# The small vectors' transfers around the first norm, in two parts

## The diff under test

ScalarE now issues only the seven transfers of the norms' gains first, which have a semaphore of their own (`norm_rows_in`). It then squares one element of `NHALF`, a tile of constants, waits for x, squares x, makes the high parts of two slots, and issues the other twelve small transfers behind them and ahead of the features' high part. TensorE turns the gains alone ahead of the norm, and the other two tiles of rows between the first two feature blocks of the projection. VectorE makes the low part of one slot ahead of the features and that of the second slot behind them, and copies the columns in two parts.

```diff
--- before.py
+++ after.py
@@ -357,7 +357,7 @@
         matmul_done, scalar_done = sem("matmul_done"), sem("scalar_done")
         vector_done, pool_done = sem("vector_done"), sem("pool_done")
         x_in, mem_in, rows_in, table_in = sem("x_in"), sem("mem_in"), sem("rows_in"), sem("table_in")
-        select_in = sem("select_in")
+        select_in, norm_rows_in = sem("select_in"), sem("norm_rows_in")
         ident_in, moe_out = sem("ident_in"), sem("moe_out")
         gain_in, last_scatter = sem("gain_in"), sem("last_scatter")
         wide_in, poolw_in, out_written = sem("wide_in"), sem("poolw_in"), sem("out_written")
@@ -672,20 +672,27 @@
                     return outs
 
 
-                pe.wait_ge(rows_in, 16 * 19)
+                def vector_columns(part, tiles):
+                    ps = open_bank("cols", part)
+                    at = 0
+                    for i in tiles:
+                        n = (72, 124, 94)[i]
+                        mm = pe.transpose(ps[:, at:at + n], GR[0:n, i, :], ident[0:n, 0:n])
+                        at += n
+                    mm.then_inc(*cpe.mark("filled", "cols", part))
+
                 pe.wait_ge(ident_in, 16)
-                ps = open_bank("cols")
-                at = 0
-                for i, n in enumerate((72, 124, 94)):
-                    mm = pe.transpose(ps[:, at:at + n], GR[0:n, i, :], ident[0:n, 0:n])
-                    at += n
-                mm.then_inc(*cpe.mark("filled", "cols"))
+                pe.wait_ge(norm_rows_in, 16 * 7)
+                vector_columns(0, (0,))
 
 
                 turn_norm(0)
                 pe.wait_ge(*after("ht", 0))
                 for b in range(2):
                     features_out("g", HT, "g", b)
+                    if b == 0:
+                        pe.wait_ge(rows_in, 16 * 12)
+                        vector_columns(1, (1, 2))
                     features_out("a", HT, "a", b)
                 tokens_out("q", HT, 512)
                 tokens_out("k", HT, 512)
@@ -1351,13 +1358,13 @@
             @block.scalar
             def _(act):
 
-                for i, tile in enumerate(ROWS):
+                def vector_rows(i, arrived):
                     at = 0
-                    for name, n in tile:
+                    for name, n in ROWS[i]:
                         src = A[name]
                         if src.shape[-1] == HD:
                             for z in range(2):
-                                act.dma_start(GR[at:at + n, i, z * HD:(z + 1) * HD], src).then_inc(rows_in, 16)
+                                act.dma_start(GR[at:at + n, i, z * HD:(z + 1) * HD], src).then_inc(arrived, 16)
                             at += n
                             continue
                         if len(src.shape) == 1:
@@ -1366,7 +1373,7 @@
                             src = src.rearrange("a b (r p) -> (a b r) p", p=P)
                         else:
                             src = src.rearrange("a (r p) -> (a r) p", p=P)
-                        act.dma_start(GR[at:at + n, i, :], src).then_inc(rows_in, 16)
+                        act.dma_start(GR[at:at + n, i, :], src).then_inc(arrived, 16)
                         at += n
 
                 def do(ins, *name):
@@ -1474,9 +1481,14 @@
                 def two(ps):
                     return ps[:, :].rearrange("p (a b) -> p a b", a=2)
 
+                vector_rows(0, norm_rows_in)
+                act.wait_ge(*after("nhalf"))
+                do(act.activation(SM[:, 15, 0:1], NHALF[:, 0:1], ACT.Square))
                 act.wait_ge(x_in, 32)
                 sumsq(0, X)
                 high(2)
+                vector_rows(1, rows_in)
+                vector_rows(2, rows_in)
                 features_high(0, HT, T1)
                 for b in range(2):
                     act.wait_ge(*after("filled", "g", b))
@@ -2015,14 +2027,18 @@
                 dve.wait_ge(*after("nhalf"))
 
                 rows_norm(0, X)
-                low(2)
-                dve.wait_ge(*after("filled", "cols"))
-                do(dve.tensor_copy(COL[:, :], psum("cols")[:, 0:NCOLS]), "read", "cols")
+                low(1)
+                dve.wait_ge(*after("filled", "cols", 0))
+                do(dve.tensor_copy(COL[:, 0:72], psum("cols", 0)[:, 0:72]), "read", "cols", 0)
                 own()
                 do(dve.tensor_tensor(GFIN, cols("norm_final_g", 0, 8), cols("norm1_2", 0, 8), ALU.mult), "gain_final")
+                turned(0, "norm_mix_g", 0, HT, T1)
+                low(1)
+                dve.wait_ge(*after("filled", "cols", 1))
+                do(dve.tensor_copy(COL[:, 72:NCOLS], psum("cols", 1)[:, 0:NCOLS - 72]), "read", "cols", 1)
+                own()
                 do(dve.tensor_tensor(cols("fx_qnorm_2", 0, LAYERS), cols("fx_qnorm_2", 0, LAYERS),
                                      cols("fx_knorm_2", 0, LAYERS), ALU.mult), "gain_scores")
-                turned(0, "norm_mix_g", 0, HT, T1)
                 dve.wait_ge(*after("u_padded"))
                 taps_done, chunk_done = [0, 0], [0] * 4
 
```

## What the kernel has to compute

```python
def rmsnorm(x, g):
    xf = x.astype(jnp.float32)
    var = jnp.mean(xf * xf, axis=-1, keepdims=True)
    return (xf * lax.rsqrt(var + EPS) * g.astype(jnp.float32)).astype(x.dtype)

def first_block(x, mem, norm_mix_g, w_in, ...):
    h = x
    for l in range(DEPTH):
        y = rmsnorm(h, norm_mix_g[l]) @ w_in[l]
        ...
        c0 = 3 * D_ATT
        conv = conformer_conv(y[..., c0:c0 + D_CONV], y[..., c0 + D_CONV:c0 + 2 * D_CONV],
                              conv_w[l], conv_b[l], conv_ln_g[l], conv_ln_b[l])
        ...
```

## Baseline

| | before |
|---|---|
| median of 3 runs | 1485.74 us |
| fastest and slowest run | 1483.89 and 1492.4 us |
| the profiled execution, its own time | 1483.83 us |
| its span | 1482.0 us |
| PE busy | 1400.0 us, 94% |
| DVE busy | 1089.7 us, 74% |
| ACT busy | 830.9 us, 56% |
| PE on the chain that ended last | 82% |
| DVE on that chain | 14% |

### One profiled run, no edit

The page is one execution under the profiler, slowest core; times in us unless marked ns, Lnnn a source line. Parts: engine busy times, 40 slices in busy tenths (PEclk is TensorE's granted clock), DMA queues, the critical chain, the costliest instruction groups (busy, mean ns, idle before and its releaser), DMA issues.

```text
span 1482.0 us, 21894 instructions
## 1 busy us (share of the span) xinstructions
PE 1400.0 (94%) x8173; PEld 1222.9 (83%) x8173; DVE 1089.7 (74%) x1582; ACT 830.9 (56%) x1145; POOL 56.1 (4%) x60
## 2 busy tenths in 40 slices
PE   4997999999999999999999998988999999999997
PEld 4885587989988987899999997767888888888886
DVE  3889565656557876655555888767898898898986
ACT  3444354543435754453434484435787787787784
POOL 0000000000002130000000013010000000000000
PEclk9998899999999999999999999997999999999998
DMA  7555042555654520455555450117998988988983
GB/s 272 173 169 170 0 143 86 171 192 179 198 182 133 170 73 1 141 169 175 197 177 193 130 171 29 58 43 284 369 334 308 376 313 312 372 322 298 378 320 120
DMA packets 162964, 292.76 MB, mean 198 GB/s; under 512 B 6832, under 2 KB 78924, under 8 KB 162764
## 3 DMA queue, kind: packets, MB, share of 16 engines
q1 hardware_dynamic: 162336, 291.08, 56.8%
q10 hardware_dynamic: 556, 0.67, 0.1%
HBM read 290.69 MB, written 1.05 MB: 197 GB/s over the span
## 4 chain that ended last, share of the span: by engine, by line
PE 82%; DVE 14%; ACT 2%; issue 1%; ACTq 0%; POOL 0%; DVEq 0%; POOLq 0%
PE bank L532 23%; PE bank L534 22%; PE bank L533 22%; DVE weights_split L1869 4%; DVE arena L2050 3%; PE bank L1169 2%; PE bank L990 1%; PE bank L981 1%; PE bank L1242 1%; PE bank L996 1%; PE bank L666 1%; PE bank L646 1%; PE bank L1008 1%; PE bank L1219 1%; DVE arena L2389 1%
## 5 line engine op out<-in xcount | busy, mean ns | idle before, releaser
L1869 DVE TENSOR_TENSOR weights_split<-weights,weights_split 128x1024 fp32r<-128x1024 f32 (+4 forms) x266 | 304.3, 1187 | 179.0 <-ACT weights_split L1395 178.9
L1395 ACT ACTIVATE weights_split<-weights 128x1024 fp32r<-128x1024 f32 (+4 forms) x266 | 258.5, 1022 | 282.1 <-PE bank L534 281.4
L532 PE MATMUL bank<-features_split,weights_split 128*128 128x256 f32 x912 | 262.7, 288 | 13.7 <-DVE weights_split L1869 4.7
L533 PE MATMUL bank<-features_split,weights_split 128*128 128x256 f32 x912 | 260.2, 285 | 0.0
L534 PE MATMUL bank<-features_split,weights_split 128*128 128x256 f32 x912 | 260.1, 285 | 0.0
L532 PE MATMUL bank<-weights_split,features_split 128*128 128x512 f32 (+3 forms) x560 | 217.1, 388 | 8.5 <-DVE features_split L1876 3.6
L534 PE MATMUL bank<-weights_split,features_split 128*128 128x512 f32 (+3 forms) x560 | 213.5, 381 | 0.0
L533 PE MATMUL bank<-weights_split,features_split 128*128 128x512 f32 (+3 forms) x560 | 213.4, 381 | 0.0
L532 PEld LDWEIGHTS bank<-features_split,weights_split 128*128 128x128 f32 x912 | 177.3, 194 | 17.4 <-DVE weights_split L1869 6.2
L533 PEld LDWEIGHTS bank<-features_split,weights_split 128*128 128x128 f32 x912 | 177.3, 194 | 0.5
L534 PEld LDWEIGHTS bank<-features_split,weights_split 128*128 128x128 f32 x912 | 177.2, 194 | 0.0
(11 more groups left out here) (362 smaller groups left out, 2267.0 us busy)
## 6 DMA issues: line engine op xcount, KB each, us to landing
weights<-in_moe_gate_dram SPq DMA_DIRECT2D x26, 1024.0 KB, 6.6
weights<-in_moe_up_dram SPq DMA_DIRECT2D x24, 1024.0 KB, 6.7
weights<-in_moe_down_dram SPq DMA_DIRECT2D x24, 1024.0 KB, 7.3
weights<-in_w_in_dram SPq DMA_DIRECT2D x20, 1024.0 KB, 5.2
weights<-in_w_up_dram SPq DMA_DIRECT2D x16, 1024.0 KB, 5.2
weights<-in_w_down_dram SPq DMA_DIRECT2D x16, 1024.0 KB, 4.9
weights<-in_w_out_dram SPq DMA_DIRECT2D x12, 1024.0 KB, 5.0
weights<-in_ffn_gate_dram SPq DMA_DIRECT2D x11, 1024.0 KB, 5.3
```

The costliest lines, as they stand in the source:

```text
L532: pe.matmul(ps, lhs(0), rhs(0), start=start, stop=False, skip_group_check=shared)
L533: pe.matmul(ps, lhs(0), rhs(1), start=False, stop=False, skip_group_check=shared)
L1395: do(act.activation(split_flat(j)[:, 0, part], raw_flat(j)[:, part], ACT.Copy), "hi", j, b)
L1869: do(dve.tensor_tensor(split_flat(j)[:, 1, part], raw_flat(j)[:, part], split_flat(j)[:, 0, part].bitcast(F32), ALU.subtract), "lo", j)
```

## A guess before measuring

The prediction took a chain through three engines before TensorE's first projection as the bound. That projection, 1.6 us earlier to 0.4 later, and transposes of at most 0.5 us summed to about -0.7 us: 1484.8 us, range 1481.5 to 1488.0.

## On the chip

The kernel needs nearly the same time, 0.33% less.

Over 20 runs each, the changed kernel took 1480.67 us in the median (1474.63 to 1487.44) and the kernel before 1485.76 us (1478.79 to 1492.4). The ratio is 0.9967 with a 95% interval of 0.9952 to 0.9982: about 4.9 us less (1485.76 times 0.0033), between 2.7 and 7.1. The change makes the kernel a little faster; the interval lies clear of 1, and the gain is larger than was forecast.

What follows compares the result with a forecast made beforehand.

Steps and rivals of the forecast that it cites:

- The path: Ahead of TensorE's first projection at 24.61 us: squares begin about 4.5 us earlier, one low part (2.3 us) leaves.
- The second slot's weights: ScalarE's high part of the second slot still ends its wait at 14.67 us and takes 2.0 us, to 16.7.
- The twelve issues: On ScalarE ahead of the features' high part: twelve moved transfers take 4.7 us, ending near 19.4 or 21.4 us.
- The sum: Whole kernel: about -0.7 us, under a tenth of a per cent of 1485.74 us.
- favourable bound: TensorE's first projection begins at 23.0 us instead of 24.61, 1.6 us earlier.
- the two orders of the issues: ScalarE's issues run while the second slot's high part computes (end near 19.4 us) or follow it (near 21.4).
- The transposes moved behind the first feature block: On TensorE: the two moved transposes cost at most 0.5 us; VectorE's wait falls where nothing else is ready.
- Later stages only shift: Behind the start of the kernel, later stages only shift; no further gain or loss was counted there.

## Review

### Why the prediction was wrong

The main cause of the measured gain of 4.9 us (2.7 to 7.1) is that TensorE's first projection begins 4.32 us earlier, at 20.29 us instead of 24.61. Two steps make it. ScalarE squares x ahead of twelve small transfers: with VectorE's order put back, so that this step acted alone, the projection began at 21.16 us. And VectorE makes one low part of weights fewer ahead of the features: with ScalarE's order put back, so that this one acted alone, it began at 21.47. Behind the start the kernel in the main shifts: with the start put off by 20 more squares, the first projection came 16.91 us later and the time rose by 19.6 us (16.0 to 23.0).

Point by point:

- **The path.** Right. The prediction named the late squares and the two low parts as the chain ahead of the first projection, and each half of the change shortened it.
- **The second slot's weights.** This step failed. ScalarE makes the high part of the second 1 MB of weights when they have landed, ahead of the twelve moved transfers and the features. The prediction held that nothing brings these weights in earlier, and left that high part at 14.67 us. It began at 12.83, 1.84 us earlier. The moved transfers themselves had delayed the weights: with the twelve issued right behind the squares, beside the weights' transfer, ScalarE waited until 14.80 us again. The size of the delay is not fixed: from issue to landing the weights took 12.0, 12.2 and 10.7 us in the three traces with the twelve beside them, and 9.9 to 10.2 in the four without. The prediction counted the transfers as time of the issuing engine and not as traffic.
- **The twelve issues.** Placed rightly on the path, mis-sized. The prediction took 4.7 us for issuing the twelve small transfers, and left open whether this runs beside the second slot's high part or behind it. It runs beside it: the first was issued at 12.84 us and the high part began at 12.83. The Trainium skill, "Advanced Engine Details and Errata", section "Sequencer and Instruction Queues", says that the sequencer pushes an engine's instruction into a queue and reads on. The trace agrees in that the issues begin 0.01 us behind the high part's start, and not 2 us behind, at its end. They took 3.89 us. With the twelve issued behind the features instead, the projection began at 18.64 us, so in the changed kernel they still cost 1.65 us there.
- **The sum.** Even the prediction's favourable bound, a projection at 23.0 us, was 2.7 us too late. Of that 1.84 are the weights and 0.84 the shorter issues (4.73 against 3.89). The forecast took about the middle between the two orders of the issues, which is -0.6 us; the text says -0.7, and the 1484.8 us given are 0.9 below the 1485.74 it started from, so its last steps do not add up. The better order came about, and with both of its terms smaller than assumed.
- **The transposes moved behind the first feature block.** Right: at most 0.5 us was allowed for them, and the lead over the kernel before fell by 0.2 us across them, from 4.68 to 4.48.
- **Later stages only shift.** Right in the mean, as the 20 squares show, and not in each execution. In the two profiled ones the lead stands at 4.47 us at 65 us, at 5.82 at 214, at 8.56 at 600, at 7.21 at 958 and at 6.3 at the end. It moves in stretches in which TensorE's granted clock differs: between 529 and 600 us it was 0.93 before and 0.98 after, and the same work took 71.4 and 68.6 us; between 890 and 958 us it was 0.98 and 0.95, and the work took 68.6 and 70.0 us. What sets these steps in one execution and not in the other was not tried and stays open.

The outcome, 1480.67 us, fell just below the lower bound of 1481.5. The prediction held the change to be less than the runs scatter; single runs do scatter by more than it, and over 20 of each it shows clearly.

### What to carry to other kernels

A small transfer has two prices: the time to issue it on an engine that works in order, and its traffic among the large transfers that someone else waits for. Before a sum says "this wait ends at 14.67 us", ask whether the change moves traffic that ran beside it. An engine that issues a transfer may still be computing what stands ahead of it, so place issues behind work that has been handed to the engine and ahead of a wait that is there anyway, and not ahead of the next link of the chain: moved behind the features' high part, the twelve let the first projection begin 1.65 us earlier still. A gain of a few microseconds in a long kernel is best read at the first instruction that the change can move, since single executions differed here by more than the change is worth.

### What was not expected of the hardware

The twelve small transfers hold some 109 KB in all (62 and 36 KB in the two largest), which at the 353 GB/s that moved from 5 to 14.5 us before the change would be about 0.3 us, an estimate from the rates in the trace. Yet beside them a 1 MB slot of weights landed about 2 us later in two traces and 0.5 to 0.8 us later in a third. Their many short rows may be the reason, but their size was not varied, and why the third differs stays open.
